# Sparse attention with its latent weights as split chunks and its latents in two parts

**Profile.** One profiled execution on the slowest core, in us unless ns is written; L12 is line 12 of the kernel. 1 busy time (PEld: TensorE's weight loads), 2 busy tenths in 40 slices (PEclk: granted clock), 3 DMA queues, 4 the chain that ended last, 5 costly groups with the idle time before them and its releaser, 6 DMA issues.

```text
span 1094.5 us, 16048 instructions
## 1 busy us (share of the span) xinstructions
PE 1080.7 (99%) x6170; PEld 943.5 (86%) x6170; DVE 786.4 (72%) x1026; ACT 565.3 (52%) x815; POOL 66.4 (6%) x168
## 2 busy tenths in 40 slices
PE   8999999999999999999999999999999999999997
PEld 7888888998978888888888888888978989888886
DVE  5966768884877777676678767667487768776674
ACT  6544444666667754444464444445456765443442
POOL 3000010110020110000010000002100101000000
PEclk9999999999999999999999999999999999999999
DMA  8756473565134356545527564553904435645540
GB/s 314 253 190 227 156 267 119 171 198 173 56 132 163 132 219 224 213 172 192 192 78 270 213 225 157 191 192 90 296 1 154 168 122 212 231 174 189 213 154 39
DMA packets 50155, 195.08 MB, mean 178 GB/s; under 512 B 3472, under 2 KB 24480, under 8 KB 31792
## 3 DMA queue, kind: packets, MB, share of 16 engines
q1 hardware_dynamic: 48832, 190.03, 49.4%
q0 software_dynamic: 1264, 4.25, 1.1%
HBM read 193.22 MB, written 1.05 MB: 178 GB/s over the span
## 4 chain that ended last, share of the span: by engine, by line
PE 87%; DVE 6%; ACT 3%; DMA 3%; issue 1%; POOL 0%; SPq 0%; POOLq 0%; DVEq 0%; ACTq 0%
PE psum L926 26%; PE psum L1039 21%; PE psum L931 14%; PE psum L1255 3%; PE psum L1024 3%; DVE w_ring L2270 1%; PE psum L1246 1%; PE psum L943 1%; PE psum L1224 1%; ACT w_ring L1608 1%; DMA raw<-in_ab_w_in 1%; PE psum L769 1%; PE psum L770 1%; PE psum L771 1%; PE psum L1131 1%
## 5 line engine op out<-in xcount | busy, mean ns | idle before, releaser
L926 PE MATMUL psum<-h_both,w_ring 128*128 128x512 f32 x1264 | 301.5, 391 | 0.0
L2270 DVE TENSOR_TENSOR w_ring<-raw,w_ring 128x2048 fp32r<-128x2048 f32 x121 | 276.0, 2281 | 24.9 <-ACT w_ring L1608 24.5
L926 PEld LDWEIGHTS psum<-h_both,w_ring 128*128 128x128 f32 x1264 | 234.8, 188 | 47.2
L1608 ACT ACTIVATE w_ring<-raw 128x2048 fp32r<-128x2048 f32 (+1 forms) x122 | 233.2, 1912 | 79.9 <-PE psum L1039 46.0
L2394 DVE TENSOR_REDUCE work<-psum 128x256 f32<-128x512 f32 x172 | 117.6, 690 | 167.3 <-PE psum L931 162.6
L1039 PE MATMUL psum<-w_ring,g_both 128*128 128x512 f32 x936 | 220.1, 390 | 0.0
L1039 PEld LDWEIGHTS psum<-w_ring,g_both 128*128 128x128 f32 x936 | 173.2, 188 | 34.3
L931 PEld LDWEIGHTS psum<-h_both,w_ring 128*128 128x128 f32 x1264 | 162.1, 191 | 6.2
L931 PE MATMUL psum<-h_both,w_ring 128*128 128x256 f32 x1264 | 164.0, 283 | 0.0
L1706 ACT ACTIVATE V<-work 128x512 f32<-128x512 f32 x44 | 27.9, 634 | 178.8 <-DVE work L2403 178.8
L2270 DVE TENSOR_TENSOR w_ring<-QT,w_ring 128x2048 fp32r<-128x2048 f32 x40 | 91.4, 2286 | 1.1 <-ACT w_ring L1608 1.0
(11 more groups left out here) (330 smaller groups left out, 1475.0 us busy)
## 6 DMA issues: line engine op xcount, KB each, us to landing
raw<-in_ffn_w_gate SPq DMA_DIRECT2D x43, 1024.0 KB, 4.8
raw<-in_ffn_w_up SPq DMA_DIRECT2D x43, 1024.0 KB, 4.8
QT<-in_ffn_w_down SPq DMA_DIRECT2D x40, 1024.0 KB, 4.8
raw<-in_ab_w_in SPq DMA_DIRECT2D x9, 1024.0 KB, 5.4
gain_row<-in_norm_g POOLq DMA_DIRECT2D x8, 512.0 KB, 5.5
raw<-in_ffn_w_down SPq DMA_DIRECT2D x4, 1024.0 KB, 4.8
raw<-in_xa_wk SPq DMA_DIRECT2D x4, 1024.0 KB, 4.8
raw<-in_ab_w_out SPq DMA_DIRECT2D x4, 1024.0 KB, 4.9
```

The source lines that it names most:

```text
L926: nc.tensor.matmul(outs[j][:, :], hi[:, k, P * j:P * (j + 1)], h_both[:, k].rearrange("p a n -> p (a n)"), start=(k == 0), stop=False)
L1608: nc.scalar.activation(w_hi[:, c % RING, 0:k * n], raw_at(c)[:, 0:k * n], ACT.Copy)\
L2270: nc.vector.tensor_tensor(w_lo[:, c % RING, 0:k * n], raw_at(c)[:, 0:k * n], w_hi[:, c % RING, 0:k * n].bitcast(F32), ALU.subtract).then_i ...
```

**Timings so far.**

| | before |
|---|---|
| median of 3 runs | 1094.33 us (1094.19 to 1094.63) |
| the profiled execution's own time | 1096.2 us |
| its span | 1094.5 us |
| granted TensorE clock, mean share of full speed | 0.998 |
| busy: TensorE / VectorE / ScalarE | 1080.7 / 786.4 / 565.3 us |
| chain that ended last: TensorE / VectorE / ScalarE / DMA | 87% / 6% / 3% / 3% |
| low part of a chunk of 128x2048 on VectorE (L2270), mean of one | 2281 ns |
| its high part on ScalarE (L1608), mean of one | 1912 ns |

**Task.**

```python
def dsa_mixer(h, w_in, cq_g, ckv_g, w_uq, w_uk, w_uv):
    cq, ckv, qi, ki, wi = jnp.split(h @ w_in, C_SPLITS, axis=-1)
    q = (rmsnorm(cq, cq_g) @ w_uq).reshape(b, s, C_HEADS, C_NOPE)      # 384 -> 8 heads x 128
    ckv = rmsnorm(ckv, ckv_g)                                          # 256
    q_lat = jnp.einsum('bshd,hcd->bshc', q, w_uk)
    ...
    for i0 in range(0, s, Q_BLOCK):                                    # 2 blocks of 128 queries
        rel = jax.nn.relu(jnp.einsum('bthd,bsd->bths', qi[:, i0:end], ki[:, :end]))
        score = jnp.einsum('bths,bth->bts', rel, wi[:, i0:end])
        _, idx = lax.top_k(jnp.where(admissible, score, -jnp.inf), kk) # 64 keys
        c_sel = jax.vmap(lambda c, i: c[i])(ckv[:, :end], idx)
        logits = jnp.einsum('bthc,btkc->bthk', q_lat[:, i0:end], c_sel) * scale
        p = jax.nn.softmax(jnp.where(valid[:, :, None, :], logits, -jnp.inf), -1)
        outs.append(jnp.einsum('bthk,btkc->bthc', p, c_sel))
    o_lat = jnp.concatenate(outs, 1)
    return jnp.einsum('bshc,hcv->bshv', o_lat, w_uv).reshape(b, s, C_HEADS * C_V)
```

**Modification.** The weights come as four chunks (`cuq.0`, `cuq.1`, `cuk`, `cuv`) that are split like the others; the transposed latents are written as a high part by ScalarE and a low part by VectorE, which then frees the bank; and each query, key and value product becomes three products. TensorE's order changes too: all relevance products, then all queries and keys, then scores and units. `three_products`, `latent` and `weights` were there already and are used in the first layer:

```diff
-    add("ca", *uq, uk[0], split=False)
-    add("cb", uk[1], *uv, split=False)
+    for i in range(2):
+        add(f"cuq.{i}", uq[i])
+    add("cuk", *uk)
+    add("cuv", *uv)
...
-    rel0.0 rel0.1 rel1.0 rel1.1 ccqT.0 ccqT.1 cckvT rel0.2 rel0.3 cuq.0.0 rel1.2 rel1.3 cuk.0 cuq.0.1
-    score{0} cuk.1 cuv.0.0 score{1} cuq.1.0 pT{0} cuk.2 cuv.1.0 pv{0} score{2} pT{1} cuq.1.1 cuk.3 pv{1} cuv.0.1
+    rel0.0 rel0.1 rel1.0 rel1.1 ccqT.0 ccqT.1 cckvT rel0.2 rel0.3 rel1.2 rel1.3 cuq.0.0 cuq.0.1 cuk.0 cuk.1
+    cuq.1.0 cuk.2 cuq.1.1 cuk.3 score{0} cuv.0.0 score{1} cuv.1.0 pT{0} pv{0} score{2} pT{1} cuv.0.1 pv{1}
...
# TensorE
             def queries(p):
-                w = resident(f"cuq.{p // 2}")
-                up(f"cuq.{p // 2}.{p % 2}", [(slice(TOK * j, TOK * (j + 1)),
-                                              [(w[:, k, HD * (2 * (p % 2) + j):HD * (2 * (p % 2) + j + 1)], latT[:, k, :])
-                                               for k in range(3)]) for j in range(2)])
+                w = weights(C[f"cuq.{p // 2}"])
+                three_products(f"cuq.{p // 2}.{p % 2}",
+                               [(slice(TOK * j, TOK * (j + 1)),
+                                 [([a[:, k, HD * (2 * (p % 2) + j):HD * (2 * (p % 2) + j + 1)] for a in w], latent(k))
+                                  for k in range(3)]) for j in range(2)])
...
             relevance(0, 3)
+            relevance(1, 2)
+            relevance(1, 3)
             ready("ccqT.0")
             ready("ccqT.1")
             queries(0)
-            relevance(1, 2)
-            relevance(1, 3)
+            queries(1)
             ready("cckvT")
             keys(0)
-            queries(1)
+            keys(1)
+            for p in (2, 3):
+                queries(p)
+                keys(p)
             sparse_scores(0)
-            keys(1)
             latent_values(0, 0)
             sparse_scores(1)
-            queries(2)
+            latent_values(1, 0)
             prob_transposes(us[0])
-            keys(2)
-            latent_values(1, 0)
             sparse_values(0)
             sparse_scores(2)
             prob_transposes(us[1])
-            queries(3)
-            keys(3)
+            latent_values(0, 1)
             sparse_values(1)
-            latent_values(0, 1)
...
# ScalarE
-            split_to(C["c.2"] + 2)
+            split_to(C["cuq.0"])
...
             evacuate("kiT", kiT[:, :, :].rearrange("p h n -> p (h n)"))
+            split_to(C["cuq.1"])
             relevance(0, 0)
             relevance(0, 1)
+            split_to(C["cuk"])
...
-                    ins = nc.scalar.activation(latT[:, k + j, :], bank(name)[:, TOK * j:TOK * (j + 1)], ACT.Copy,
+                    ins = nc.scalar.activation(lat_hi[:, k + j, :], bank(name)[:, TOK * j:TOK * (j + 1)], ACT.Copy,
                                                scale=pcol[:, CCQ + k + j:CCQ + k + j + 1])
-                ins.then_inc(freed[name][0], 1)
+                ins.then_inc(lat_hi_done, 1)
...
+            queries(0)
+            split_to(C["cuv"])
+            queries(1)
             keys(0)
             split_to(C["co.0"])
...
# VectorE
+            split_to(C["cuq.0"])
             for name, a, b in (("ccq", 0, QL), ("cckv", QL, QL + KVL)):
...
-            split_to(C["qi.1"] + 2)
+            split_to(C["cuq.1"])
...
-            for t, i in RELEVANCE:
-                relevance(t, i)
+            relevance(0, 0)
+            relevance(0, 1)
+            split_to(C["cuk"])
+            relevance(1, 0)
+            relevance(1, 1)
+            dve.wait_ge(lat_hi_done, 6)
+            for name, k in (("ccqT.0", 0), ("ccqT.1", 2), ("cckvT", 3)):
+                for j in range(1 if name == "ccqT.1" else 2):
+                    ins = nc.vector.scalar_tensor_tensor(lat_lo[:, k + j, :], bank(name)[:, TOK * j:TOK * (j + 1)],
+                                                         pcol[:, CCQ + k + j:CCQ + k + j + 1],
+                                                         lat_hi[:, k + j, :].bitcast(F32), ALU.mult, ALU.subtract)
+                ins.then_inc(freed[name][0], 1)
+            for i in (2, 3):
+                relevance(0, i)
+            for i in (2, 3):
+                relevance(1, i)
+            split_to(C["cuv"])
             top_rounds(0, range(rounds))
             top_mask(0)
             row_max(us[0])
```

More of the change, by code:

```diff
@@ L207 @@
 CROSSES = (2, 6)
-LAST_USE = {"ua": "ktok", "uqn": "uqn.1", "ukv": "v.1", "ca": "cuq.1.1", "cb": "cuv.1.1"}
-UNSPLIT = ("ua", "ca", "cb")
+LAST_USE = {"ua": "ktok", "uqn": "uqn.1", "ukv": "v.1", "cuq.0": "cuq.0.1", "cuq.1": "cuq.1.1", "cuk": "cuk.3",
+            "cuv": "cuv.1.1"}
+UNSPLIT = ("ua",)
 PAIRED = {"vm.0": "vm.1", "xv0.0": "xv0.1"}
-RESIDENT = {"uqr": ("ua", 0), "mwq": ("ua", 1), "mwk": ("ua", 2), "cuq.0": ("ca", 0), "cuq.1": ("ca", 1), "cuk_0": ("ca", 2), "cuk_1": ("cb", 0), "cuv_0": ("cb", 1),
-            "cuv_1": ("cb", 2)}
+RESIDENT = {"uqr": ("ua", 0), "mwq": ("ua", 1), "mwk": ("ua", 2)}
 def build(nc, A, out):
@@ L621, in _ @@
                         load(c)
-                    elif name != "cb":
+                    else:
                         load_resident(c)
-                    if name == "co.0":
-                        load_resident(C["cb"])
                     c += 1
@@ L1484, in queries @@
             def queries(p):
-                w = resident(f"cuq.{p // 2}")
-                up(f"cuq.{p // 2}.{p % 2}", [(slice(TOK * j, TOK * (j + 1)),
-                                              [(w[:, k, HD * (2 * (p % 2) + j):HD * (2 * (p % 2) + j + 1)], latT[:, k, :])
-                                               for k in range(3)]) for j in range(2)])
-            def keys(p):
[L1491 to L1494, removed]
+                w = weights(C[f"cuq.{p // 2}"])
[3 more added lines that the diff above has]
+                                  for k in range(3)]) for j in range(2)])
+            def keys(p):
+                w = weights(C["cuk"])
+                o = slice(HD * (p // 2), HD * (p // 2 + 1))
+                three_products(f"cuk.{p}", [(slice(TOK * j, TOK * (j + 1)),
+                                             [([a[:, 2 * (2 * (p % 2) + j) + k, o] for a in w], latent(3 + k))
+                                              for k in range(2)]) for j in range(2)])
             def latent_values(i, t):
-                w = resident(f"cuv_{i}").rearrange("p (h k) n -> p h k n", h=4)
-                up(f"cuv.{i}.{t}", [(slice(0, 512), [(tile(latT[:, 3 + k, :], t), w[:, :, k, :]) for k in range(2)])])
+                o = slice(HD * i, HD * (i + 1))
+                w = [a.rearrange("p (h k) n -> p h k n", h=4)[:, :, :, o] for a in weights(C["cuv"])]
+                three_products(f"cuv.{i}.{t}", [(slice(0, 512), [(latent(3 + k, slice(P * t, P * (t + 1))),
+                                                                  [a[:, :, k, :] for a in w]) for k in range(2)])])
             us = units_of("dsa")
@@ L2042, in _ @@
             relevance(0, 3)
-            queries(0)
             relevance(1, 2)
             relevance(1, 3)
+            queries(0)
+            split_to(C["cuv"])
+            queries(1)
             keys(0)
             split_to(C["co.0"])
-            queries(1)
             keys(1)
+            for p in (2, 3):
+                queries(p)
+                keys(p)
             exps(us[0])
             latent_values(0, 0)
-            queries(2)
+            latent_values(1, 0)
+            prob_copy(us[0])
             exps(us[1])
-            prob_copy(us[0])
-            keys(2)
-            latent_values(1, 0)
             output_hi(us[0])
+            split_to(C["co.1"])
+            exps(us[2])
             prob_copy(us[1])
[L2059 to L2062, removed]
+            latent_values(0, 1)
             output_hi(us[1])
-            latent_values(0, 1)
+            exps(us[3])
             prob_copy(us[2])
-            exps(us[3])
             latent_values(1, 1)
```

**Outcome.** The edit cost 0.92% of the run time.

The changed kernel took 1104.19 us (median of 4 runs, 1103.14 to 1106.5) where the kernel before took 1094.48 us beside it: slower by 9.7 us, on the medians; the ratio of the runs on record is 1.0092 (95% interval 1.008 to 1.0105).

The account below looks back on a forecast made before the run. TensorE alone was taken to bound the kernel up to 791.86, and VectorE to be nearly dense from the first row maximum to its last normalisation. 5.9 less 2.4 less about 0.5 gave +3.0 us: 1097.3 us, range 1092.0 to 1099.8.

Parts of the forecast that it names:

- 5.9 us of delay: Sparse attention: VectorE's first row maximum, at 805.62 before, starts about 5.9 us later, as the first score comes near 811.4.
- 2.4 us of slack: Between VectorE's last normalisation (842.78 plus 0.69) and TensorE taking its result at 845.84: 2.4 us credited against the delay.
- 0.5 us of gaps: Behind the first row maximum: idle gaps that close, credited with about 0.5 us against the delay.
- product time: TensorE's forty query and key products fall from 17.3 to 14.4 us; with the value products 4.1 us saved in all.
- wait for the low latents: TensorE idles about 2 us before the relevance products, until VectorE's low latents free the four rotating banks.
- What stood behind it: Behind TensorE's idle time come the relevance products; the queries were to begin near 796.6.
- top rounds: VectorE's rounds ahead of the first row maximum: later by the value split, done near 809.4, before the first score.
- one-for-one step: VectorE nearly dense from the first row maximum; expected for the low-part move: maximum 2.0 to 2.3 us earlier, end following equally.

**Why the prediction was wrong.**

The main cause: VectorE's first row maximum in the sparse attention starts 8.40 us later, and all of it reaches the end of the stage. It waits for TensorE's first score, and ahead of that score now stand all forty query and key products (14.5 us), behind a wait of 2.11 us for the low latents and twelve relevance records that took 4.02 us. All this is counted from VectorE's split of the weight chunk `c.2`, which both kernels have: from there to TensorE's closing products (the 18 that end the output rows) the time grows by 8.93 us, from 83.79 to 92.72. The direction was right; the size forecast, +3.0 us, was a third of the measured +9.7 us. The forecast was 5.9 us of delay less 2.4 us of slack less 0.5 us of gaps; the trace has 8.40 us of delay and 0.53 us on top. The remaining 0.8 us of the 9.7 lie outside this stretch or between executions.

- The product time was right. Forty query and key products took 14.5 us where 14.4 was forecast from 0.12 us a step, against 17.3 us in float32: one float32 product took 0.432 us and one fp32r product 0.12, so three of these save little. The Trainium skill, "FP8 and Floating Point Precision", section "TensorE Precision Notes", says that true float32 goes through the array four times; the trace's factor of 3.6 is near that.
- The wait for the low latents was right: forecast about 2 us, measured 2.11 us.
- What stood behind it was mis-sized. The queries were forecast to begin 30.4 us behind the split of `c.2` and began at 32.8 (797.01 less 764.18). TensorE's granted clock went to its lower level (0.50) behind the idle 2.11 us, and the twelve relevance records took 4.02 us. With transposes of the identity in that gap the clock stayed at 1.00 and they took 2.44 us, so about 1.6 of the 2.4 us are the lower clock. So the first maximum was 8.4 us late, not 5.9. The top rounds were mis-sized too: forecast to end 43.3 us behind the split, they ended at 46.1, as VectorE waited 2.98 us for the high part of the value weights. That stayed hidden, as the score came later still.
- The step that failed was the credit of 2.4 us of slack and 0.5 us of gaps that would close: none of it came back. The slack was read at the last unit, between VectorE's normalisation and TensorE's transposes. In the changed kernel that distance is still there: 849.77 + 0.69 to 852.80, 2.34 us. TensorE fills it with its own work for earlier units (output rows and values), so it is not room. The chain of waits of the changed kernel passes from VectorE to TensorE at the third and fourth unit, and TensorE is dense from there; slack had to be read at that passage, where it was 0.7 us before (fourth unit, 823.55 to 824.22) and 1.3 us after. VectorE takes 17.93 us from the first maximum to that normalisation in both traces. From first maximum to closing products all eight kernels that were traced took 43.9 to 44.9 us, save one that lost 3 us more at the lower clock.
- Each half of the change alone gives most of the delay. With the order alone, in float32, the kernel took 1103.6 us (ratio 1.0075), the first maximum came 6.90 us late, and VectorE stood 8.93 us waiting for the first score. With the splits alone, in the old order, it took 1101.0 us (1.0052), and the first maximum came 6.08 us late: the low latents hold TensorE's banks and the split of the value weights stands ahead of the top rounds. The two delays meet in one instruction, so they do not add.
- With the splits alone and the high part of the value weights made early, moving VectorE's low part of them out of that path brought the first maximum 3.94 us forward and the closing products 3.90 us, in one execution each. That fits the one-for-one step; part of it was the clock, which stayed up in that execution. Over all runs the ratio fell by 0.0011 only (1.0042 to 1.0031, with overlapping intervals).
- Putting ScalarE's copies of the probabilities ahead of the exponentials, as before the change, gave 0.85 us behind the first maximum in the trace: a side cost of the new order that the prediction had not seen. The ratio fell from 1.0092 to 1.0063, more than the trace explains; the rest is open.

**What to carry to other kernels.**

Where one engine and then another are dense behind some instruction, that instruction's start sets the time: look for what releases it on each engine, take the later one, and read slack where the chain passes from one engine to the other, not at the end. Work that fills TensorE while another engine runs costs little there; stacked in front of that instruction, it delays everything behind it even if it has become shorter. When a bank's release moves to a second engine, count the wait that this puts into TensorE's list and the slow products behind it.

**What was not expected of the hardware.**

A wait of 2.1 us on TensorE was followed by 0.50 of granted clock in the changed kernel, and by 0.58 and 0.57 in two stretches of 2 us (795 to 799) with the splits alone. With the value split moved into VectorE's gap the clock stayed at 1.00 behind a wait of the same length, though TensorE's list is the same as with the splits alone. So one list may or may not pay for it. The like happens at the kernel's start. In 10 to 15 us the granted clock was 1.00 in four of the eight traces, and the split of `c.2` started at 763.18 to 764.72 us; it was 0.66 in three, with the split at 766.10 to 766.34; and 0.50 in one, with the split at 768.95. The kernel before is among the three and the changed kernel among the four. This is why whole spans misled here and stretches counted from a common instruction did not.
